# The retention's group norm taken out of the MoBA heads and put into the units of the gate projections, its rows turned one unit later

### What does this kernel compute?

```python
def hybrid_mixer(h, w_in, ...):
    p = h @ w_in
    (cq, ckv, k_rope, mq, mk, mv, rq, rk, rv, rg, g_mla, g_moba, g_ret) = jnp.split(p, IN_SPLIT_IDX, axis=-1)
    o_mla = mla_branch(...)
    o_moba = moba_branch(mq, mk, mv, cos_moba, sin_moba)
    o_ret = retention_branch(rq, rk, rv, rg, ret_gn_w, ret_gn_b, cos_ret, sin_ret)
    merged = (jax.nn.sigmoid(g_mla) * (o_mla @ w_branch_mla)
              + jax.nn.sigmoid(g_moba) * (o_moba @ w_branch_moba)
              + jax.nn.sigmoid(g_ret) * (o_ret @ w_branch_ret))
    return merged @ w_out

def retention_branch(q, k, v, g, gn_w, gn_b, cos, sin):
    ...
    mu = jnp.mean(o, axis=-1, keepdims=True)
    var = jnp.mean(jnp.square(o - mu), axis=-1, keepdims=True)
    o = (o - mu) * lax.rsqrt(var + GN_EPS)
    o = o.transpose(0, 2, 1, 3).reshape(B, S, RET_V_W) * gn_w.astype(f32) + gn_b.astype(f32)
    return jax.nn.silu(g) * o.astype(g.dtype)
```

### What does the change do?

Steps 0 to 3 of the group norm leave MoBA heads 1 to 4 and stand ahead of units 50, 51, 52 and 53; step 4 moves from ahead of unit 54 to ahead of unit 55. The wait for the norm's parameters moves with them. The transposes of the normed rows, and their splits on ScalarE and VectorE, move from ahead of unit 57 to ahead of unit 58. No operation is added or removed.

```diff
 MOBA_UNITS = [1, 1, 1, 1, 1, 1, 1, 1, 1, 1]
+RET_OUT, RET_TURN = (50, 51, 52, 53, 55), 58
...
 # tensor_program, first_layer
-        s.to(57)
+        s.to(RET_TURN)
         pe.wait_ge(*n.next("rows_ready"))
         turn_half("ret", 0, lambda t, k: L.y[:, t, COLS + k * P:COLS + (k + 1) * P])
...
 # scalar_program, first_layer
-        s.to(57)
+        s.to(RET_TURN)
         split_half("ret", 0)
...
 # vector_program, first_layer
-        dve.wait_ge(*n.dma("params_loaded", 2 * (ln + 1)))
-        softmax_heads("moba", MOBA_H, MOBA_D ** -0.5, MOBA_UNITS, lambda h: retention_out(h - 1) if 1 <= h < 5 else None)
+        softmax_heads("moba", MOBA_H, MOBA_D ** -0.5, MOBA_UNITS, lambda h: None)
         if ln == LAYERS - 1:
             tell("consts_used")
         split("moba", 1)
-        s.to(54)
-        retention_out(4)
-        s.to(57)
+        dve.wait_ge(*n.dma("params_loaded", 2 * (ln + 1)))
+        for step, u in enumerate(RET_OUT):
+            s.to(u)
+            retention_out(step)
+        s.to(RET_TURN)
         split_half("ret", 0)
```

### What does the profiler show before the change?

How to read it: one execution, slowest core, us unless ns; L and a number is a source line. 1 busy time by engine, 2 the same in 40 slices (tenths; PEclk the granted TensorE clock), 3 DMA queues, 4 the chain that set the end, 5 groups by cost and what they waited for, 6 DMA issues and landing times.

```text
span 1875.0 us, 24913 instructions
## 1 busy us (share of the span) xinstructions
PE 1836.4 (98%) x9042; PEld 1511.5 (81%) x9042; DVE 1200.5 (64%) x2094; ACT 975.5 (52%) x1559; POOL 127.9 (7%) x52
## 2 busy tenths in 40 slices
PE   8999999999999999999999999999989999999997
PEld 7887888888887888888877887888877778878886
DVE  6767773556767673556768567545676685675556
ACT  5556554444546554444634656445557356564444
POOL 0000028200000018300000000000000000000000
PEclk9999999999999999999999999999999999999999
DMA  7555555566545555555634445656556344556562
GB/s 245 150 145 147 174 193 173 190 191 189 169 135 151 179 190 177 186 182 172 220 109 135 134 152 174 192 148 220 178 155 197 95 146 134 162 166 189 174 209 100
DMA packets 167773, 315.34 MB, mean 168 GB/s; under 512 B 10250, under 2 KB 22748, under 8 KB 167524
## 3 DMA queue, kind: packets, MB, share of 16 engines
q1 hardware_dynamic: 167332, 313.14, 53.7%
q10 hardware_dynamic: 320, 0.60, 0.1%
HBM read 312.65 MB, written 1.05 MB: 167 GB/s over the span
## 4 chain that ended last, share of the span: by engine, by line
PE 90%; DVE 7%; issue 2%; ACT 1%; DMA 0%; DVEq 0%; ACTq 0%
PE acc L578 79%; PE mix L545 4%; DVE lo L1508 2%; PE mix L874 1%; PE mix L862 1%; PE mix L605 1%; PE mix L625 1%; PE mix L843 1%; PE mix L637 1%; DVE x L1611 0%; PE mix L805 0%; PE mix L830 0%; DVE xTl L1538 0%; PE mix L888 0%; PE mix L810 0%
## 5 line engine op out<-in xcount | busy, mean ns | idle before, releaser
L1071 ACT ACTIVATE hi<-raw 128x1024 fp32r<-128x1024 f32 (+2 forms) x600 | 615.6, 1032 | 537.0 <-PE acc L578 509.4
L1508 DVE TENSOR_TENSOR lo<-raw,hi 128x1024 fp32r<-128x1024 f32 (+3 forms) x552 | 646.3, 1187 | 251.8 <-ACT hi L1071 236.6
L578 PE MATMUL acc<-hi,xTh 128*128 128x512 f32 (+3 forms) x1760 | 690.8, 392 | 13.7 <-DVE lo L1508 11.5
L578 PE MATMUL acc<-hi,xTl 128*128 128x512 f32 (+3 forms) x1760 | 674.1, 383 | 0.0
L578 PE MATMUL acc<-lo,xTh 128*128 128x512 f32 (+3 forms) x1760 | 673.2, 382 | 0.0
L578 PEld LDWEIGHTS acc<-hi,xTh 128*128 128x128 f32 x1760 | 332.8, 189 | 89.5 <-issue 27.6
L578 PEld LDWEIGHTS acc<-hi,xTl 128*128 128x128 f32 x1760 | 332.3, 189 | 64.7
L578 PEld LDWEIGHTS acc<-lo,xTh 128*128 128x128 f32 x1760 | 333.0, 189 | 58.9 <-issue 1.0
L1043 POOL TENSOR_TENSOR lo<-raw,hi 128x1024 fp32r<-128x1024 f32 x48 | 127.7, 2689 | 639.8 <-ACT hi L1071 639.8
L578 PE MATMUL acc<-hi,hTh 128*128 128x512 f32 x432 | 168.9, 391 | 0.1
L578 PE MATMUL acc<-hi,hTl 128*128 128x512 f32 x432 | 168.2, 389 | 0.0
(11 more groups left out here) (225 smaller groups left out, 1549.7 us busy)
## 6 DMA issues: line engine op xcount, KB each, us to landing
raw<-in_w_in SPq DMA_DIRECT2D x192, 512.0 KB, 3.8
raw<-in_w_ffn_in SPq DMA_DIRECT2D x80, 512.0 KB, 4.4
raw<-in_w_mlp_up SPq DMA_DIRECT2D x64, 512.0 KB, 3.9
raw<-in_w_mlp_down SPq DMA_DIRECT2D x64, 512.0 KB, 4.6
raw<-in_w_ffn_out SPq DMA_DIRECT2D x44, 512.0 KB, 4.4
raw<-in_w_out SPq DMA_DIRECT2D x32, 512.0 KB, 4.0
raw<-in_w_o_gla SPq DMA_DIRECT2D x16, 512.0 KB, 3.7
raw<-in_w_o_attn SPq DMA_DIRECT2D x16, 512.0 KB, 3.7
```

The costliest lines, as they stand in the source:

```text
L578: last = nc.tensor.matmul(out, a[:, t * P:(t + 1) * P], w[:, slot, part, 0:c.n], start=(k == 0 and a is ah and w is L.hi), stop=(k == c.k_ ...
L1071: nc.scalar.activation(L.plan.part(L.hi, u), L.plan.part(L.raw, u), ACT.Copy).then_inc(*n.up("hi_ready"))
L1508: v.tensor_tensor(lo, raw, hi.bitcast(F32), ALU.subtract).then_inc(*n.up("low_by_dve"))
```

### How fast was the old version?

| what | value |
|---|---|
| median of 3 runs | 1876.73 us (1876.29 to 1878.77) |
| the profiled execution's own time | 1876.86 us |
| its span in the trace | 1875.0 us |
| granted TensorE clock | 0.997 |
| busy PE / PEld / DVE / ACT | 98% / 81% / 64% / 52% |
| the chain that ended last | PE 90%, DVE 7%, issue 2%, ACT 1% |
| 146 to 154 us: PE busy, DVE busy | 7.51 us, 7.45 us of 8.00 |
| 154 to 162 us: PE busy, DVE busy | 6.53 us, 7.61 us of 8.00 |
| 170 to 180 us: PE busy, DVE busy | 10.00 us, 5.46 us of 10.00 |
| eight units without other work on PE (49 to 56) | 177.19 to 199.10 us, 2.74 us each |

### Faster or slower?

The edit hardly moved the run time (-0.24%).

| kernel | median | runs | lowest to highest |
|---|---|---|---|
| before | 1877.20 us | 10 | 1876.29 to 1879.54 |
| changed | 1873.09 us | 10 | 1872.45 to 1873.96 |

The ratio of the changed kernel to the one before is 0.9976, with a 95% interval of 0.9968 to 0.9985: by it 4.5 us less, between 2.8 and 6.0 us. The two medians differ by 4.1 us. The span of the profiled execution went from 1875.0 to 1871.2 us.

The account below looks back on a forecast made before the run. The prediction took TensorE to bound the kernel, with VectorE mattering only where its program order makes TensorE wait. Its terms summed as 1876.7 - 4.2 + 0.9 = 1873.4 us, with a range of 1871.7 to 1875.8 us.

Parts of the forecast that it names:

- the waits for the probabilities: MoBA heads, both layers: TensorE's six waits before transposing the probabilities, 4.0 us in all, were expected to go.
- Their size, 4.2 us: Gain in the MoBA heads: about 4 us, perhaps 4.5 with TensorE's restarts; the sum took off 4.2 us.
- The cost at unit 55: TensorE waits for low part 55, ending at 194.0 against 193.6: some 0.45 us, 0.9 us over both layers.
- VectorE would catch up behind unit 55: Behind unit 55, low part 56 ends near 195.2 against 196.3, and step 4 (1.2 us) fits.
- turning the rows at unit 58: Leaves two units, 5.5 us, for a split of under 3 us and the next read-out; expected gain nothing.
- The total, 1873.4 us: Whole kernel: 1876.7 - 4.2 + 0.9 = 1873.4 us, with a range of 1871.7 to 1875.8 us.
- Within 0.2%: Whole kernel's time stays within 0.2% of the kernel before; chance 0.55.
- faster by over 0.2%: Whole kernel's time falls below the line of 0.2% at 1873.0 us; chance 0.40.
- The way to slower: Low parts of units 54 to 57 all late, 3 us a layer: 1878.5 us; slower by over 0.2%, chance 0.05.

### Why was the prediction right, and where it was off?

**Main cause.** The kernel became faster (1877.20 to 1873.09 us, ratio 0.9976) because TensorE no longer waits for VectorE in the MoBA heads. Before, four steps of the group norm (1.6, 3.1, 2.1 and 2.5 us) stood on VectorE in four heads running, and the scaled probabilities came late three times in each of two layers, 4.0 us by the list of waits and 4.55 us by the starts of the instructions. With the norm behind the heads these waits are gone. Against it stand two new waits of 0.42 us, one a layer, which make unit 55 of the weight stream start 0.58 us late: its low part, the subtraction of 1.2 us that VectorE makes for each unit, now comes behind a step of the norm. With the turn one unit later alone the time was 1877.17 us (nothing); with the norm's move alone 1873.26 us (all of it).

**That the waits for the probabilities would go: right.** The list of TensorE's waits has no row for the probabilities any more, and its idle time from 136 to 176 us fell from 1.96 us to nothing.

**Their size, 4.2 us: slightly low.** The prediction put them between the listed 4.0 us and 4.5 us with restarts, and took 4.2. The starts say 2.26 us in the first layer and 2.29 us in the second. A listed wait counts from the end that the profile shows for the last product, and that lies behind the start of the next one even where nothing waits: products are shown 0.39 us long and start 0.23 us apart.

**The cost at unit 55: right in place, low in size.** The prediction had low part 55 end at 194.0 us where TensorE wanted it at 193.6, hence 0.45 us a layer. In the trace, which runs about 2.2 us earlier there, the wait is 0.42 us, exactly at that unit and in both layers. But the unit starts 0.58 us late, so the term is 1.16 us and not 0.9 us. Together the two terms give 4.55 - 1.16 = 3.4 us, where the sum had 3.3 us: two misses of one kind that cancel. With steps 3 and 4 one unit later both waits vanish and the kernel took 1872.24 us.

**That VectorE would catch up behind unit 55: right.** Low part 56 came straight after 55, and no later unit was held up. **That turning the rows at unit 58 would be worth nothing: right.** With that part of the change alone the kernel took 1877.17 us against 1877.22 us, and TensorE has no wait there in either kernel.

**The total, 1873.4 us: 0.3 us high, and that close partly by luck.** The sum took off 3.3 us from 1876.7 us, the median of three runs; over ten runs the kernel before took 1877.2 us. The gain of the medians is 4.1 us, so the gain was forecast 0.8 us too small and the starting time 0.5 us too low. 3.4 us of the gain are placed in the trace. The rest, 0.4 us in the span and 0.7 us in the medians, isn't settled: it lies outside the changed stretches. TensorE's waits for low parts from 1600 to 1680 us, for one, fell from 2.2 to 1.8 us, and they read 1.8 or 2.2 us in other kernels that are alike there too. The interval of 2.8 to 6.0 us holds 3.4.

**The chances.** "Within 0.2%" had 0.55 and "faster by over 0.2%" 0.40. The ratio of 0.9976 is beyond the line, on the side with the smaller chance, but the line lies inside its interval, so the runs don't decide between the two. The way to slower, with low parts 54 to 57 all late by 3 us a layer, did not come. The prediction's own working left unit 54 0.6 us (190.3 against 190.9 us); in the trace low part 54 ends at 188.1 us and unit 54 starts at 188.77 us, 0.7 us later, and only 55 is late.

**What the prediction had not seen** is that the norm need not leave the heads. It read the waits as the price of having the steps there. Each head's step stands behind that head's maximum, so the places are counted by heads from 0 to 7, and place 8 is behind the last head. With steps 0 to 3 at places 1, 3, 5 and 8 instead of 1, 2, 3 and 4 the kernel took 1872.72 us, with no wait in the heads and none at unit 55. At places 2, 4, 6 and 8 it took 1873.80 us, with 0.7 us of waits a layer. With steps 0 to 3 left out of the changed kernel it took 1872.38 us. So, once spread over the right places, the norm costs no time that these runs resolve. In the changed kernel's trace VectorE waits in the heads like this (us in total, times, longest):

```profile
DVE prob L1666 <- PE mix L662: 8.5, 4, 2.5
...
DVE prob L1666 <- PE mix L626: 1.1, 2, 0.6
```

Three waits of the first row are the room behind heads 1, 3 and 5, where the next pair's scores are not there yet (2.4 to 2.5 us each); the fourth, 1.3 us, stands ahead of head 0. The second row is the room behind heads 2 and 4 (0.6 us each). As an estimate from these rows: four steps at places 1 to 4 are 9.4 us against two such pairs of heads, about 5.9 us. That leaves 3.5 us, of which TensorE waited 2.3 us; that the rest was covered by VectorE's lead is argued and not measured.

The Trainium skill, "PSUM — Partial Sum Buffer", section "Engine vs sequencer instructions", says that the queues of ScalarE, VectorE and GpSimd are strict FIFO. The trace agrees: low part 55 stood behind step 3 until 190.69 us, while with step 3 one unit later it ended at 189.3 us. The Trainium skill's page "Perfetto Trace Analysis", section "Optimization Strategies", asks to keep the matmul engine busy and to work on whatever it waits for. The runs agree: taking the waits away by spacing the steps gave 1872.72 us, and leaving out the 9.4 us of work a layer altogether gave 1872.38 us, a difference smaller than the spread of either kernel's runs.

### What carries over to other kernels?

When an engine off the critical path makes the bounding one wait, sum its work between two deadlines, not over the stage: here 9.4 us at four places running made TensorE wait 2.3 us a layer, the same steps behind heads 1, 3, 5 and the last head nothing, and behind heads 2, 4, 6 and the last head 0.7 us. Before moving such work to a quieter stage, lay its pieces and the recurring work (here one low part of 1.2 us per unit of 2.74 us) end to end against the consumer's starts; this found the one late unit to within 0.2 us. Read the price of a wait from the starts on both sides of it, since the listed idle time was up to 0.2 us short here.

### What did the runs show of the hardware that was not expected?

TensorE's granted clock falls to its lower level (1.2 of 2.4 GHz) for a short stretch at a few places in the later layers, and not at the same ones in every trace: from 990 to 1000 us its mean is 0.85 in the kernel before, 0.83 in the changed one and 1.00 in the one with the rows alone turned later. The stretch from 1360 to 1380 us (columns as above), first before, then the changed kernel:

```profile
1360.00:1380.00 20.00, 14.88 (x70) 11.20 (x68) 16.58 (x34) 12.42 (x30) 0.00 (x0) 1.00 0.35 105
```

```profile
1360.00:1380.00 20.00, 17.75 (x74) 13.48 (x75) 15.96 (x41) 12.06 (x26) 0.00 (x0) 0.91 0.43 126
```

The mean clock is 1.00 and 0.91. The higher busy time in the changed kernel is no more work: about five products there start 0.43 us apart instead of 0.23 us, 1.0 us in all. Shortly ahead of them TensorE had waited 2.2 us, as it had in the kernel before, where the clock did not fall. The slow products cost nothing, because the next thing is a wait for rows of x, which shrank from 1.6 to 0.3 us:

```profile
1364.01 0.63 PE L579 MATMUL acc<-lo,xTh 128*128 128x512 f32 x1
1364.44 0.63 PE L579 MATMUL acc<-hi,xTl 128*128 128x512 f32 x1
1365.39 0.66 PE L600 MATMUL mix<-const,x 128*128 128x128 f32 x4 [0.32 <-DVE x L1612]
```

In the kernel with steps 3 and 4 one unit later the slow products came behind that wait, which was there in full, and nothing behind them took the loss up: the eight starts from 1365.47 to 1368.93 us took 3.5 us, against 1.9 us in the trace with the turn left at unit 57, where the clock did not fall there.

```profile
1364.12 0.66 PE L600 MATMUL mix<-const,x 128*128 128x128 f32 x4 [1.59 <-DVE x L1612]
1365.47 0.77 PE L579 MATMUL acc<-hi,xTh 128*128 128x512 f32 x1 [0.69 <-DVE lo L1509]
1366.04 0.63 PE L579 MATMUL acc<-lo,xTh 128*128 128x512 f32 x1
```

That is why the span of its profiled execution is 1871.5 us, no shorter than that of the changed kernel, though it was 1.3 us ahead before that point. One trace of each kernel does not show whether the place of the fall belongs to the kernel or to the execution. Three tenths of a microsecond in one trace's span are no measure of a change in another stage; the starts around the changed place are.
